# The merge stage of a streaming-encoder step: residual, embedding and first gate blocks handled in runs of 384 tokens instead of whole rows

## Chip, core and metric

One core of a Trainium2 chip runs the whole step. The metric is the device time of one execution in microseconds (us), the median of the runs. The engines are TensorE (PE in the profile, its weight loads PEld), VectorE (DVE), ScalarE (ACT), GpSimd (POOL) and SyncE (SP), whose queue issues the transfers.

## What is computed

The step is one layer over 1152 tokens, 1024 of a prompt and 128 of eight samples. Only its end is touched by the change:

```
mix = concat(oA * silu(zA), oB * silu(zB)) @ w_out        # samples: oB gets its per-head RMSNorm here
h   = x + RMSNorm_post(mix)
y   = h + sigmoid(h @ w_gate) * RMSNorm_ple(p @ w_ple)
```

w_out and w_gate are 1024 x 1024, w_ple is 256 x 1024, all in fp32. Every fp32 operand of the two large products is split into a high and a low part (fp32r), and each product is made of three passes (high x high, high x low, low x high). The product with w_ple is made directly in fp32.

## The kernel before

The stages before (projection, two attentions, the samples' attention with its gates) are the same in both kernels. The function `merge` is the last stage. Tensors lie feature-major: 8 blocks of 128 features (index j or k) by 1152 tokens, and the tokens are cut into NCH = 3 runs of 384 (index n); the samples' 128 tokens are at the end of the third run. A PSUM accumulator `acc[s]` has three banks, one for each run, and there are two of them; `small` has two banks for sums.

The work has three parts, each of 8 output blocks: the product with w_out (blocks 0 to 7), the embedding `embed` (p @ w_ple, blocks 8 to 15) and the gate (h @ w_gate, blocks 16 to 23).

Each engine has one queue, written out by hand:

- At the stage's beginning ACT squares the samples' attention output (L1627), makes high parts of whole rows of 1152 (L1631), and DVE makes the low parts (`low`, L1796). The samples' sub-norm goes PE sums (L1765), DVE mean (L206), ACT root (L210), DVE diagonal (L1806), PE spread (L1761), DVE scaling and gating (L1812, L1816). PE does the sums first, then the first block of w_out; its first matmul waits for a whole row's high and low part.
- Weights: SP loads a block of 512 KB, ACT makes its high part (`high`, L1618), POOL its low part (`low`, L1694). There are two slots.
- DVE takes each w_out block out of PSUM (L1842), ACT squares it (L1624), DVE adds the squares up (L1824, L1827). PE sums over features (`statistics`, L1748), DVE and ACT make the reciprocal root, PE spreads it to all partitions (`to_all`, L1757), DVE keeps it in `rms` (L1837).
- Then DVE scales whole rows of mix (L1848); the residual is added by DVE for rows 0 and 2 (L1853) and by POOL for the other six (L1703); ACT makes the high part of h (L1664), DVE the low part (L1796).
- PE in the meantime multiplies the embedding (L1741, w_ple lies in the weights' slots); ACT moves its blocks out of PSUM into `mix` as rows of mix come free (L1646, L1654, L1657). The eight embedding blocks end before the first gate block begins.
- The embedding's own norm: ACT squares `mix` again, DVE adds, PE sums within the second gate block (before its k = 5) and spreads within the third (before its k = 2). ACT's sigmoids of gate blocks (L1682, the last one by runs, L1686) and weight splits alternate; DVE does scale, product with the sigmoid, and sum (L1863, L1870, L1872); SP stores.

Of the kernel before, what the change touches and what calls it, by code (L numbers as in the profile page):

```python
# [1508 lines left out]
def merge(nc, w_slot, z_sample, xT, pT, w_out, w_gate, w_ple, yT, qo, ident, ones, g_sub, g_post, g_ple):  # L1509
# [5 lines left out]
    PLE0, GATE0, END = NB, 2 * NB, 3 * NB  # L1515
    with ExitStack() as ctx:
# [5 lines left out]
        w_raw, w_hi, w_lo = weight_slots(mk, w_slot)  # L1522
        work = [mk.sb(f"work{s}", [P, TOK]) for s in range(2)]
# [22 lines left out]
        normed, h_by_dve, h_by_pool = mk.sem("normed"), mk.sem("h_by_dve"), mk.sem("h_by_pool")  # L1546
# [3 lines left out]
        def split_count(j):  # L1550


            return j if j < PLE0 else j - GATE0 + NB

        def loads_of_slot(j):

            here = j // 2 + 1 if j < PLE0 else NB // 2 + 1 + (j >= GATE0) * ((j - GATE0) // 2 + 1)
            return here - (j % 2 == 0 if j < PLE0 or j >= GATE0 else j < PLE0 + NB // 2)

        BY_DVE = (0, 2)  # L1560

        def wait_h(eng, j):
            if j in BY_DVE:
                eng.wait_ge(h_by_dve, 1 + BY_DVE.index(j))
            else:
                eng.wait_ge(h_by_pool, sum(i not in BY_DVE for i in range(j + 1)))

        def ple_weights(j):

            return w_raw[j // 4][:].rearrange("p (b k) c -> p b k c", k=PKT)[:, j % 4]  # L1570
# [4 lines left out]
        def _(sp):  # L1575
            sp.dma_start(w_raw[1][:], w_out[1]).then_inc(w_in[1], 16)
            for j in range(2, 4):
                if j > 2:
                    sp.wait_ge(w_lo_done, split_count(j - 2))
                sp.dma_start(w_raw[j % 2][:], w_out[j]).then_inc(w_in[j % 2], 16)  # L1580
# [4 lines left out]
            for j in range(4, NB):  # L1585
                sp.wait_ge(w_lo_done, split_count(j - 2))
                sp.dma_start(w_raw[j % 2][:], w_out[j]).then_inc(w_in[j % 2], 16)
            for r in range(2):
                sp.wait_ge(w_lo_done, split_count(NB - 2 + r))
                sp.dma_start(w_raw[r][:].rearrange("p (b k) c -> p b (k c)", k=PKT),  # L1590
                             w_ple[4 * r:4 * r + 4].rearrange("b p k c -> p b (k c)")).then_inc(w_in[r], 16)
            for r in range(2):
                sp.wait_ge(product, PLE0 + 4 * r + 4)
                sp.dma_start(w_raw[r][:], w_gate[r]).then_inc(w_in[r], 16)
# [5 lines left out]
            for j in range(2, NB):  # L1600
                sp.wait_ge(w_lo_done, split_count(GATE0 + j - 2))
                sp.dma_start(w_raw[j % 2][:], w_gate[j]).then_inc(w_in[j % 2], 16)
                if j >= 4:
                    store_y(j - 4)
# [8 lines left out]
        def _(act):  # L1613
            def high(j):
                act.wait_ge(w_in[j % 2], 16 * loads_of_slot(j))
                if j >= 2:
                    act.wait_ge(product, j - 1 if j < PLE0 or j >= GATE0 + 2 else NB)
                act.activation(w_hi[j % 2][:], w_raw[j % 2][:], ACT.Copy).then_inc(w_hi_done, 1)  # L1618
# [7 lines left out]

            act.activation(work[0][:, 0:BH * P].rearrange("p (h t) -> p h t", h=BH), sample_o,  # L1627
                           ACT.Square).then_inc(sub_squared, 1)
            for k in range(KT):
                act.wait_ge(gated, 1 if k < AG else 2)  # L1630
                act.activation(a_hi[:, k, :], qo[:, k, :], ACT.Copy).then_inc(a_hi_done, 1)  # L1631
                if k == 0:
                    sub_norm.scalar(act)
                if k == AG - 1:
                    high(1)
# [4 lines left out]
            for j in range(NB - 2, NB):  # L1640
                act.wait_ge(mix_out, j + 1)
                square(j, 0)
            for j in range(2):
                act.wait_ge(product, PLE0 + j + 1)
                act.wait_ge(added, NB - 1 + j)
                act.activation(by_runs(work[j][:]), acc[j][:, :, 0:RUN], ACT.Copy).then_inc(ple_out, 1)  # L1646
                if j == 0:
                    mix_norm.scalar(act)

            def take_ple(j):  # L1650
                wait_h(act, j)
                if j < 2:
                    act.wait_ge(ple_out, 2)
                    act.activation(mix[:, j, :], work[j][:], ACT.Copy).then_inc(ple_moved, 1)  # L1654
                else:
                    act.wait_ge(product, PLE0 + j + 1)
                    act.activation(by_runs(mix[:, j, :]), acc[j % 2][:, :, 0:RUN], ACT.Copy).then_inc(ple_out, 1)  # L1657

            for j in range(NB):
                if j == 1:  # L1660
                    take_ple(2)
                if j != 2:
                    take_ple(j)
                act.activation(a_hi[:, j, :], x[:, j, :], ACT.Copy).then_inc(h_hi_done, 1)  # L1664
                if j == NB // 2:
                    high(GATE0)
            high(GATE0 + 1)
            act.wait_ge(ple_out, NB)
            act.wait_ge(ple_moved, 2)
            for j in range(NB):  # L1670
                square(j, NB)
            ple_norm.scalar(act)

            for j in range(GATE0, END):
                i = j - GATE0
                act.wait_ge(product, j + 1)
                if i < 2:
                    act.wait_ge(added, 2 * NB)
                else:
                    act.wait_ge(ple_gated, i - 1)  # L1680
                if j < END - 1:
                    act.activation(by_runs(work[j % 2][:]), acc[j % 2][:, :, 0:RUN], ACT.Sigmoid).then_inc(sigmoid, 1)  # L1682
                else:
                    for n in range(NCH):
                        act.wait_ge(product, j + 1 + n)
                        act.activation(run(work[j % 2][:], n), acc[j % 2][:, n, 0:RUN], ACT.Sigmoid).then_inc(sigmoid, 1)  # L1686
                if j + 2 < END:
                    high(j + 2)

        @block.gpsimd  # L1690
        def _(pool):
            def low(j):
                pool.wait_ge(w_hi_done, split_count(j))
                pool.tensor_tensor(w_lo[j % 2][:], w_raw[j % 2][:], w_hi[j % 2][:].bitcast(F32),  # L1694
                                   ALU.subtract).then_inc(w_lo_done, 1)

            for j in range(1, NB):
                low(j)
            pool.wait_ge(x_in, 16 * KT)
            for j in range(1, NB):  # L1700
                if j not in BY_DVE:
                    pool.wait_ge(normed, j + 1)
                    pool.tensor_tensor(x[:, j, :], x[:, j, :], mix[:, j, :], ALU.add).then_inc(h_by_pool, 1)  # L1703
                if j == NB // 2 + 1:
                    low(GATE0)
            for j in range(GATE0 + 1, END):
                low(j)

        @block.tensor
        def _(pe):  # L1710
            def free_banks(j):

                if j >= GATE0 + 2:
                    pe.wait_ge(sigmoid, j - GATE0 - 1)
                elif j >= PLE0 + 2:
                    pe.wait_ge(ple_out, j - PLE0 - 1)
                elif j >= 2:
                    pe.wait_ge(mix_out, j - 1)

            def multiply(j, parts=(), between={}):  # L1720
                if j > 0:
                    pe.wait_ge(w_lo_done, split_count(j))
                free_banks(j)
                for k in range(KT):
# [4 lines left out]
                    for n in range(NCH):  # L1729
                        last = three_passes(pe, acc[j % 2][:, n, 0:RUN], w_hi[j % 2][:, k, :], w_lo[j % 2][:, k, :],  # L1730
                                            run(a_hi[:, k, :], n), run(a_lo[:, k, :], n),
                                            start=(k == 0), stop=(k == KT - 1))
                last.then_inc(product, 1)

            def embed(j):
                i = j - PLE0
                pe.wait_ge(w_in[i // 4], 16 * loads_of_slot(j))
                free_banks(j)
                for k in range(PKT):
                    for n in range(NCH):  # L1740
                        last = pe.matmul(acc[j % 2][:, n, 0:RUN], ple_weights(i)[:, k, :], run(p_emb[:, k, :], n),  # L1741
                                         start=(k == 0), stop=(k == PKT - 1))
                last.then_inc(product, 1)
# [18 lines left out]

            pe.wait_ge(sub_squared, 1)
# [211 lines left out]
```

## Time and profile before

| | |
|---|---|
| time, median of 3 runs | 861.43 us (859.52 to 863.58) |
| the profiled execution | 859.36 us, span from first to last instruction 857.6 us |
| mean granted TensorE clock | 0.974 of full speed |
| PE busy | 796.6 us (93%) |
| DVE, ACT, POOL busy | 415.4, 332.4, 191.2 us |
| share of PE in the chain that ended last | 25% of the span |

Times in rows are counted from the span's start. A timeline row gives start, duration, engine, line, operation, output <- inputs, tile shapes, count, and in brackets how long the engine had been idle and who ended that. Consecutive alike instructions are merged into one row (x24). Busy times of neighbours on one engine can overlap by about 0.1 us, as an instruction starts before the one ahead has left the engine. The stage `merge` begins at 592.6 us. One PE matmul of the program on plain fp32 operands shows as two records.

### The profile page before, as it was taken

What the parts mean: (1) busy time and instruction counts of PE and PEld (TensorE: products, weight loads), DVE (VectorE), ACT (ScalarE), POOL (GpSimd) and SP (SyncE); (2) the same over time, 40 slices, a digit from 0 to 9 for tenths busy, and PEclk for the clock granted to TensorE, in tenths of its full rate; (3) what the DMA queues carried; (4) which work ended last, traced back from release to release, by engine and by line L of the source; (5) the groups of instructions that cost most, each with busy time, mean ns of one, the idle gap of its engine ahead of it and who ended that gap; (6) DMA issues with size and microseconds to landing.
All of it is one profiled execution on the core that took longest, in us unless ns stands there. A gap on an engine that the chain in (4) does not pass through costs nothing. (4 is left out here: it accounts for less than half of the span.)

```text
span 857.6 us, 13113 instructions
## 1 busy us (share of the span) xinstructions
PE 796.6 (93%) x5207; PEld 711.0 (83%) x5207; DVE 415.4 (48%) x971; ACT 332.4 (39%) x679; POOL 191.2 (22%) x165
## 2 busy tenths in 40 slices
PE   5999999999988989788879999997999998899998
PEld 5999999999975657655569989996999984598998
DVE  6743231010038889589762223223423338966553
ACT  7421011100006878699764433445312114462111
POOL 0121121221211000145452322222221103812220
PEclk9999999999997999979999999998999999999999
DMA  8143333203002000193036677741811100102201
GB/s 331 50 151 128 121 127 140 77 25 108 0 9 66 2 1 1 35 361 115 1 122 231 236 269 260 269 163 50 324 31 45 50 1 24 49 25 105 105 39 73
DMA packets 35993, 92.58 MB, mean 108 GB/s; under 512 B 4696, under 2 KB 13912, under 8 KB 33752
## 3 DMA queue, kind: packets, MB, share of 16 engines
q1 hardware_dynamic: 33488, 82.23, 26.8%
q10 hardware_dynamic: 2448, 9.57, 3.0%
q8 instruction: 38, 0.62, 0.3%
q14 instruction: 19, 0.16, 0.1%
HBM read 76.13 MB, written 16.58 MB: 108 GB/s over the span
## 5 line engine op out<-in xcount | busy, mean ns | idle before, releaser
L233 PE MATMUL in_acc<-in_x_hi,w_hi 128*128 128x384 f32 x216 | 74.2, 344 | 8.6 <-DVE in_x_lo L427 8.6
L234 PE MATMUL in_acc<-in_x_lo,w_hi 128*128 128x384 f32 x216 | 73.7, 341 | 0.0
L235 PE MATMUL in_acc<-in_x_hi,w_lo 128*128 128x384 f32 x216 | 73.7, 341 | 0.0
L233 PE MATMUL in_acc<-in_x_hi,in_w_hi 128*128 128x384 f32 x216 | 73.3, 339 | 0.0
L233 PE MATMUL mrg_acc<-mrg_a_hi,w_hi 128*128 128x384 f32 x192 | 67.2, 350 | 6.3 <-issue 3.0
L235 PE MATMUL in_acc<-in_x_hi,in_w_lo 128*128 128x384 f32 x216 | 73.0, 338 | 0.0
L234 PE MATMUL in_acc<-in_x_lo,in_w_hi 128*128 128x384 f32 x216 | 72.8, 337 | 0.0
L234 PE MATMUL mrg_acc<-mrg_a_lo,w_hi 128*128 128x384 f32 x192 | 65.5, 341 | 0.0
L235 PE MATMUL mrg_acc<-mrg_a_hi,w_lo 128*128 128x384 f32 x192 | 65.5, 341 | 0.0
L842 ACT ACTIVATE ahead_ring<-ahead_ring,diff_nmax 128x1024 f32<-128x1024 f32 (+7 forms) x64 | 49.0, 769 | 40.4 <-DVE diff_nmax L799 40.0
L233 PE MATMUL mrg_acc<-mrg_a_hi,mrg_w_hi 128*128 128x384 f32 x192 | 64.2, 334 | 0.0
L235 PE MATMUL mrg_acc<-mrg_a_hi,mrg_w_lo 128*128 128x384 f32 x192 | 64.1, 334 | 0.0
L234 PE MATMUL mrg_acc<-mrg_a_lo,mrg_w_hi 128*128 128x384 f32 x192 | 64.1, 334 | 0.0
L473 DVE SCALAR_TENSOR_TENSOR qo<-in_acc,plane 128x1152 f32<-128x1152 f32 x8 | 10.9, 1358 | 91.4 <-PE in_acc L235 91.4
L741 PE MATMUL diff_score<-plane,qo 64*128 64x512 f32 (+3 forms) x192 | 43.8, 563 | 9.9 <-DVE diff_nmax L790 5.0
L233 PEld LDWEIGHTS in_acc<-in_x_hi,w_hi 128*128 128x128 f32 x216 | 41.1, 190 | 8.7 <-issue 8.6
L463 DVE TENSOR_TENSOR plane<-in_acc,plane 128x1152 f32<-128x1152 f32 x9 | 12.2, 1356 | 68.2 <-PE in_acc L235 68.2
L323 ACT ACTIVATE in_w_hi<-plane 128x1024 fp32r<-128x1024 f32 x9 | 9.6, 1061 | 91.1 <-PE in_acc L235 76.6
L233 PEld LDWEIGHTS mrg_acc<-mrg_a_hi,w_hi 128*128 128x128 f32 x192 | 37.2, 194 | 8.0 <-issue 5.9
L369 POOL TENSOR_TENSOR w_lo<-w_raw,w_hi 128x1024 fp32r<-128x1024 f32 x8 | 19.2, 2395 | 108.3 <-ACT w_hi L323 108.3
L1842 DVE COPY mrg_mix<-mrg_acc 128x1152 f32<-128x1152 f32 x8 | 10.9, 1358 | 66.0 <-PE mrg_acc L235 66.0
L233 PEld LDWEIGHTS in_acc<-in_x_hi,in_w_hi 128*128 128x128 f32 x216 | 41.1, 190 | 0.1
(250 smaller groups left out, 1979.7 us busy)
## 6 DMA issues: line engine op xcount, KB each, us to landing
ahead_ring<-kb_cache SPq DMA_DIRECT2D x16, 1024.0 KB, 7.2
ahead_ring<-vb_cache SPq DMA_DIRECT2D x16, 1024.0 KB, 8.3
qo<-xT SPq DMA_DIRECT2D x16, 576.0 KB, 7.5
w_raw<-w_in SPq DMA_DIRECT2D x11, 512.0 KB, 4.1
plane<-w_in SPq DMA_DIRECT2D x9, 512.0 KB, 3.6
h_scratch<-qo SPq DMA_DIRECT2D x8, 576.0 KB, 5.2
plane<-h_scratch SPq DMA_DIRECT2D x8, 576.0 KB, 15.2
yT<-mrg_mix SPq DMA_DIRECT2D x7, 576.0 KB, 2.8
```

The costliest lines, as they stand in the source:

```text
L233: pe.matmul(out, w_hi, x_hi, start=start, stop=False)
L234: pe.matmul(out, w_hi, x_lo, start=False, stop=False)
L235: return pe.matmul(out, w_lo, x_hi, start=False, stop=stop)
L323: act.activation(w_hi[j % 2][:], w_raw[j % 2], ACT.Copy).then_inc(w_hi_done, 1)
L369: pool.tensor_tensor(w_lo[j % 2][:], w_raw[j % 2], w_hi[j % 2][:].bitcast(F32), ALU.subtract).then_inc(w_lo_done, 1)
L463: dve.tensor_tensor(by_runs(to), acc_runs(r), by_runs(rms), ALU.mult).then_inc(evacuated, 1)
L473: dve.scalar_tensor_tensor(out=by_runs(qo[:, k, :]), in0=acc_runs(j % 2), scalar=-SCALE, in1=by_runs(rms), op0=ALU.mult, op1=ALU.mult).the ...
L741: last = pe.matmul(score[m][:, c:c + n], qo[rows, BH + h, t * P:(t + 1) * P], kT[rows, h + 1, c:c + n], start=True, stop=True)
L842: act.activation(prob[i % 4][:, m, 0:n], prob[i % 4][:, m, 0:n], ACT.Exp, scale=-1.0, bias=nmax[i % 2][:, m:m + 1], accum_out=norm[i % 2][ ...
L1842: dve.tensor_copy(by_runs(mix[:, j, :]), acc[j % 2][:, :, 0:RUN]).then_inc(mix_out, 1)
```

## The change

Beginning: the high and low parts of the attention output are made in pieces (one feature block by one run, 384 tokens), run after run. PE multiplies the first run of block 0 ahead of the samples' sums, then the second run of block 0 and the first of block 1, then the spread, and the third runs of both blocks last. Transfers of x wait for the third run's low parts.

Residual: DVE scales, adds and splits pieces of a run at a time; POOL adds nothing any more. ACT's high parts of h are pieces too. `rms` is kept run by run.

Embedding: 24 pieces with a PSUM bank each; w_ple gets room of its own (one tile of z and one new tile), so that the slots hold gate weights already. Six pieces are held in `work` and moved later, then four more.

Gate: blocks 0 and 1 are multiplied run by run between the embedding pieces. Sigmoids go to the room of p. The embedding's sums stand before k = 7 of the third gate block, its spread before k = 4 of the fourth. ACT takes the first gate block's sigmoid ahead of the squares and the second's behind them.

The diff's core:

```diff
+    HELD = 12
+    SPARE = 2 * NCH
+    BANK_LATE = (2, 4, 5, 1, 2, 5, 2, 5, 5, SPARE, 5, SPARE)
...
+        order = (embeds(0, 15) + [("gate", 0, 0), ("gate", 1, 0)] + embeds(15, 16) + [("gate", 0, 1), ("gate", 1, 1)]
+                 + embeds(16, 20) + [("gate", 0, 2)] + embeds(20, PIECES) + [("gate", 1, 2)])
...  SP
             for k in range(KT):
-                sp.wait_ge(a_lo_done, k + 1)
+                sp.wait_ge(a_lo_done, 2 * KT + k + 1)
                 sp.dma_start(x[:, k, :], xT[:, k, :]).then_inc(x_in, 16)
...  ACT, beginning
+            for e in range(KT):
+                a_high(e)
             act.activation(work[0][:, 0:BH * P].rearrange("p (h t) -> p h t", h=BH), sample_o,
                            ACT.Square).then_inc(sub_squared, 1)
+            high(1)
+            for e in range(KT, 2 * KT):
+                a_high(e)
+            sub_norm.scalar(act)
+            for e in range(2 * KT, 3 * KT):
+                act.wait_ge(gated, 1 if e - 2 * KT < AG else 2)
+                a_high(e)
...  ACT, behind the product with w_out
+            for e in range(6):
+                hold(e)
+                if e == 0:
+                    high(GATE0 + 1)
+                if e == 2:
+                    mix_norm.scalar(act)
+            for e in range(NB):
+                h_high(e)
+                if e < 6:
+                    move(e)
+                else:
+                    take(e)
+                if NB + e < HELD:
+                    hold(NB + e)
+            for e in range(NB, 2 * NB):
+                h_high(e)
+                if e < HELD:
+                    move(e)
+            for e in range(HELD, 2 * NB):
+                take(e)
+            for e in range(2 * NB, PIECES):
+                h_high(e)
+                if e >= 21:
+                    take(e - 5)
+            take(19)
+            high(GATE0 + 2)
+            for e in range(20, PIECES):
+                take(e)
...
+            gate(0)
             for j in range(NB):
                 square(j, NB)
+                if j == 3:
+                    high(GATE0 + 3)
+            gate(1)
             ple_norm.scalar(act)
+            for i in range(2, NB):
+                gate(i)
+                if GATE0 + i + 2 < END:
+                    high(GATE0 + i + 2)
...  POOL
-                    pool.tensor_tensor(x[:, j, :], x[:, j, :], mix[:, j, :], ALU.add).then_inc(h_by_pool, 1)
...  PE
+            first_blocks(0, 0)
             pe.wait_ge(sub_squared, 1)
...
+            first_blocks(0, 1)
+            first_blocks(1, 0)
+            spread_sub()
+            first_blocks(1, 1)
+            first_blocks(0, 2)
+            first_blocks(1, 2)
...
+            multiply(GATE0 + 2, between={7: lambda: statistics(1)})
+            multiply(GATE0 + 3, between={4: lambda: to_all(1)})
...  DVE
+            for idx in range(PIECES):
+                n, j = divmod(idx, NB)
+                if j == 0:
+                    keep(0, n)
+                    dve.wait_ge(rms_done, n + 1)
+                dve.scalar_tensor_tensor(out=piece(mix, idx), in0=piece(mix, idx), scalar=g_post[:, j:j + 1],
+                                         in1=run(rms[:], n), op0=ALU.mult, op1=ALU.mult).then_inc(normed, 1)
+                if idx >= 1:
+                    residual(idx - 1)
+                if idx >= 3:
+                    h_low(idx - 3)
```

Names used: `hold(e)` copies embedding piece e from its bank to `work`, `move(e)` from there to `mix`, `take(e)` from its bank to `mix` directly; `h_high(e)` and `h_low(e)` make the parts of piece e of h, `residual(e)` adds x. Piece e is feature block e mod 8 of run e // 8, and lies in bank e mod 6 for e below 12, later in `BANK_LATE[e - 12]`. `early_gate(i, n)` (in `order`: ("gate", i, n)) is run n of gate block i, in bank 3 i + n; it waits until the last embedding piece in that bank has been held or taken, and for i = 0 before each k for piece 8 n + k of h.

## Rows read from the trace of the kernel before

**Rows 1.** The page, first part: busy time, share of span, instructions.
```profile
PE 796.6 (93%) x5207; PEld 711.0 (83%) x5207; DVE 415.4 (48%) x971; ACT 332.4 (39%) x679; POOL 191.2 (22%) x165
```
**Rows 2.** Stretches: length, busy PE, PEld, DVE, ACT, POOL; PEclk, DMA share, GB/s.
```profile
596.16:602.30 6.14, 6.14 (x16) 5.11 (x17) 5.13 (x12) 4.09 (x4) 1.97 (x1) 0.50 0.11 44
625.20:699.90 74.70, 74.70 (x432) 74.70 (x432) 23.14 (x11) 12.32 (x11) 11.99 (x5) 1.00 0.11 36
723.80:733.50 9.70, 9.67 (x24) 5.32 (x24) 9.70 (x5) 6.11 (x6) 7.35 (x2) 0.82 0.00 1
745.93:749.20 3.27, 3.27 (x11) 3.27 (x11) 3.27 (x2) 0.95 (x1) 3.24 (x1) 0.51 0.39 158
436.62:440.00 3.38, 2.88 (x14) 2.30 (x15) 3.17 (x5) 3.38 (x10) 2.12 (x2) 1.00 0.00 0
```
**Rows 3.** Who PE waited for, whole span: us, times, longest.
```profile
PE mrg_acc L1741 <- ACT mrg_mix L1657: 4.7, 3, 3.4
...
PE mrg_acc L233 <- issue: 3.0, 1, 3.0
PE smp_acc L233 <- DVE split L1370: 2.9, 1, 2.9
...
PE mrg_acc L233 <- POOL w_lo L1694: 1.5, 1, 1.5
```
**Rows 4.** Timeline of the stage's beginning: ACT, DVE, PE.
```profile
592.65 0.63 ACT L1627 ACTIVATE mrg_work<-qo 128x512 f32<-128x512 f32 x1 [1.52 <-PEq L1143]
...
594.66 1.36 DVE L1796 TENSOR_TENSOR mrg_a_lo<-qo,mrg_a_hi 128x1152 fp32r<-128x1152 f32 x1
...
596.16 0.66 PE L233 MATMUL mrg_acc<-mrg_a_hi,w_hi 128*128 128x384 f32 x1 [1.78 <-DVE mrg_a_lo L1796]
...
625.22 1.36 DVE L1842 COPY mrg_mix<-mrg_acc 128x1152 f32<-128x1152 f32 x1 [11.12 <-PE mrg_acc L235]
```
**Rows 5.** Timeline: single instructions on 384 or 512 columns, ACT and DVE.
```profile
577.65 0.49 ACT L1458 ACTIVATE smp_swish<-smp_acc 128x384 f32<-128x384 f32 x1
578.04 0.45 ACT L1482 ACTIVATE qo<-smp_mixed 64x64 f32<-64x64 f32 x2
...
471.40 0.55 DVE L1375 TENSOR_TENSOR smp_swish<-smp_acc,smp_swish 128x384 f32<-128x384 f32 x1
...
601.20 0.75 DVE L1812 SCALAR_TENSOR_TENSOR qo<-qo,mrg_gain_sub,mrg_small 128x512 f32<-128x512 f32 x1 [0.82 <-PE mrg_small L1761]
```
**Rows 6.** DMA issues of 590 to 640 us: count, size, us to landing.
```profile
qo<-xT SPq DMA_DIRECT2D x8, 576.0 KB, 7.4
```
**Rows 7.** Timeline of PE behind the product with w_out.
```profile
704.24 2.17 PE L1748 MATMUL mrg_small<-consts,mrg_total 128*128 128x1 f32 x18 [0.31 <-DVE mrg_total L1827]
...
710.23 2.43 PE L1757 MATMUL mrg_small<-mrg_total,consts 128*128 128x384 f32 x6
712.49 7.90 PE L1741 MATMUL mrg_acc<-mrg_p_emb,w_raw 128*128 128x384 f32 x24
```
**Rows 8.** Timeline of DVE in the same stretch.
```profile
711.07 1.20 DVE L1837 COPY mrg_rms<-mrg_small 128x384 f32<-128x384 f32 x2 [1.46 <-PE mrg_small L1757]
...
716.09 2.74 DVE L1848 SCALAR_TENSOR_TENSOR mrg_mix<-mrg_mix,gain,mrg_rms 128x1152 f32<-128x1152 f32 x2
...
718.93 3.59 DVE L1853 TENSOR_TENSOR qo<-qo,mrg_mix 128x1152 f32<-128x1152 f32 x1
```
**Rows 9.** Timeline of the embedding's norm and the next weight split.
```profile
752.73 2.21 ACT L1624 ACTIVATE mrg_work<-mrg_mix 128x1152 f32<-128x1152 f32 x2
...
758.12 8.67 DVE L1827 TENSOR_TENSOR mrg_total<-mrg_total,mrg_work 128x1152 f32<-128x1152 f32 x6 [1.23 <-ACT mrg_work L1624]
...
770.28 1.28 ACT L1682 ACT_TABLE_LOAD   x1
771.57 1.14 ACT L1682 ACTIVATE mrg_work<-mrg_acc 128x1152 f32<-128x1152 f32 x1
...
773.73 2.36 POOL L1694 TENSOR_TENSOR w_lo<-w_raw,w_hi 128x1024 fp32r<-128x1024 f32 x1 [18.05 <-ACT w_hi L1618]
```

More of the change, by code:

```diff
@@ L1522, in merge @@
         w_raw, w_hi, w_lo = weight_slots(mk, w_slot)
+        ple_half = [z_sample, mk.sb("ple_w", [P, SEQ])]
+        swish = [p_emb[:, s, :] for s in range(2)]
         work = [mk.sb(f"work{s}", [P, TOK]) for s in range(2)]
@@ L1555, in loads_of_slot, with piece @@
[L1555 to L1566, printed above, removed]
+        def piece(tensor, e):
+            return run(tensor[:, e % NB, :], e // NB)
@@ new lines, in held, with bank_of, bank, taken @@
+        def held(e):
+            slot = e % NB
+            return run(work[slot // NCH][:], slot % NCH)
+        def bank_of(e):
+            return e % (2 * NCH) if e < HELD else BANK_LATE[e - HELD]
+        def bank(b):
+            return small[:, 1, 0:RUN] if b == SPARE else acc[b // NCH][:, b % NCH, 0:RUN]
+        def taken(e):
+            return TAKEN.index(e) + 1
+        def moved(e):
+            return MOVED.index(e) + 1
+        def embeds(first, last):
+            return [("ple", e) for e in range(first, last)]
@@ new lines, in merge, with after, gate_done, last_in_bank @@
+        order = (embeds(0, 15) + [("gate", 0, 0), ("gate", 1, 0)] + embeds(15, 16) + [("gate", 0, 1), ("gate", 1, 1)]
+                 + embeds(16, 20) + [("gate", 0, 2)] + embeds(20, PIECES) + [("gate", 1, 2)])
+        def after(what):
+            return NB + order.index(what) + 1
+        def gate_done(i):
+            return after(("gate", i, NCH - 1)) if i < 2 else NB + len(order) + i - 1
+        def last_in_bank(b, before):
+            users = [w[1] for w in order[:before] if w[0] == "ple" and bank_of(w[1]) == b]
+            return users[-1] if users else None
@@ L1613, in _, with high @@
         def _(act):
[L1614 to L1618, printed above, removed]
+            def high(q):
+                act.wait_ge(w_in[q % 2], 16 * ((q + 1) // 2))
+                if q >= GATE0 + 2:
+                    act.wait_ge(product, gate_done(q - GATE0 - 2))
+                elif q >= 2:
+                    act.wait_ge(product, q - 1)
+                act.activation(w_hi[q % 2][:], w_raw[q % 2][:], ACT.Copy).then_inc(w_hi_done, 1)
             def square(j, counted):
@@ L1624, in square, with a_high @@
                 act.activation(work[j % 2][:], mix[:, j, :], ACT.Square).then_inc(squared, 1)
+            def a_high(e):
+                act.activation(piece(a_hi, e), piece(qo, e), ACT.Copy).then_inc(a_hi_done, 1)
+            for e in range(KT):
+                a_high(e)
             act.activation(work[0][:, 0:BH * P].rearrange("p (h t) -> p h t", h=BH), sample_o,
                            ACT.Square).then_inc(sub_squared, 1)
[L1629 to L1635, printed above, removed]
+            high(1)
[5 more added lines that the diff above has]
+                a_high(e)
             for j in range(2, NB):
@@ L1659, in _ @@
[L1659 to L1669, printed above, removed]
+            act.wait_ge(mix_out, NB - 1)
+            square(NB - 2, 0)
+            high(GATE0)
@@ new lines, in _, with hold, move @@
+            act.wait_ge(mix_out, NB)
+            square(NB - 1, 0)
+            def hold(e):
+                act.wait_ge(product, after(("ple", e)))
+                if e < NB:
+                    act.wait_ge(added, NB - 1 + e // NCH)
+                else:
+                    act.wait_ge(ple_moved, moved(e - NB))
+                act.activation(held(e), bank(bank_of(e)), ACT.Copy).then_inc(ple_out, 1)
+            def move(e):
+                act.wait_ge(ple_out, taken(e))
+                act.activation(piece(mix, e), held(e), ACT.Copy).then_inc(ple_moved, 1)
@@ new lines, in take, with h_high @@
+            def take(e):
+                act.wait_ge(product, after(("ple", e)))
+                act.activation(piece(mix, e), bank(bank_of(e)), ACT.Copy).then_inc(ple_out, 1)
+            def h_high(idx):
+                act.wait_ge(h_done, idx + 1)
+                act.activation(piece(a_hi, idx), piece(x, idx), ACT.Copy).then_inc(h_hi_done, 1)
+            for e in range(6):
[3 more added lines that the diff above has]
+                if e == 2:
+                    mix_norm.scalar(act)
@@ new lines, in _, with gate @@
+            take(19)
+            high(GATE0 + 2)
+            for e in range(20, PIECES):
+                take(e)
+            def gate(i):
+                act.wait_ge(product, gate_done(i))
+                if i >= 2:
+                    act.wait_ge(ple_gated, i - 1)
+                if i < NB - 1:
+                    act.activation(by_runs(swish[i % 2]), acc[i % 2][:, :, 0:RUN], ACT.Sigmoid).then_inc(sigmoid, 1)
+                else:
+                    for n in range(NCH):
+                        act.wait_ge(product, gate_done(i) + n)
+                        act.activation(run(swish[i % 2], n), acc[i % 2][:, n, 0:RUN], ACT.Sigmoid).then_inc(sigmoid, 1)
@@ L1670, in _ @@
+            act.wait_ge(ple_out, PIECES)
+            act.wait_ge(ple_moved, len(MOVED))
+            gate(0)
             for j in range(NB):
                 square(j, NB)
+                if j == 3:
+                    high(GATE0 + 3)
+            gate(1)
             ple_norm.scalar(act)
[L1674 to L1688, printed above, removed]
+            for i in range(2, NB):
+                gate(i)
+                if GATE0 + i + 2 < END:
+                    high(GATE0 + i + 2)
@@ L1690, in _, with low @@
         @block.gpsimd
         def _(pool):
-            def low(j):
-                pool.wait_ge(w_hi_done, split_count(j))
-                pool.tensor_tensor(w_lo[j % 2][:], w_raw[j % 2][:], w_hi[j % 2][:].bitcast(F32),
+            def low(q):
+                pool.wait_ge(w_hi_done, q)
+                pool.tensor_tensor(w_lo[q % 2][:], w_raw[q % 2][:], w_hi[q % 2][:].bitcast(F32),
                                    ALU.subtract).then_inc(w_lo_done, 1)
-            for j in range(1, NB):
-                low(j)
@@ L1699, in _ @@
[L1699 to L1702, printed above, removed]
-                    pool.tensor_tensor(x[:, j, :], x[:, j, :], mix[:, j, :], ALU.add).then_inc(h_by_pool, 1)
[L1704 to L1707, printed above, removed]
+            for q in range(1, GATE0 + 2):
+                low(q)
+            for q in range(GATE0 + 2, END):
+                low(q)
@@ L1709, in _, with free_banks @@
         @block.tensor
         def _(pe):
[L1711 to L1723, printed above, removed]
+            def free_banks(q):
+                if q >= GATE0 + 2:
+                    pe.wait_ge(sigmoid, q - GATE0 - 1)
+                elif q >= 2:
+                    pe.wait_ge(mix_out, q - 1)
@@ new lines, in free_bank, with multiply @@
+            def free_bank(what, b):
+                last = last_in_bank(b, order.index(what))
+                if b == SPARE and last is None:
+                    pe.wait_ge(rms_done, 2)
+                elif last is None:
+                    pe.wait_ge(mix_out, NB - 1 + b // NCH)
+                else:
+                    pe.wait_ge(ple_out, taken(last))
+            def multiply(q, parts=(), between={}):
+                if q > 0:
+                    pe.wait_ge(w_lo_done, q)
+                free_banks(q)
@@ L1733, in multiply, with embed, early_gate @@
                 last.then_inc(product, 1)
[L1735 to L1738, printed above, removed]
+            def embed(e):
+                free_bank(("ple", e), bank_of(e))
                 for k in range(PKT):
-                    for n in range(NCH):
-                        last = pe.matmul(acc[j % 2][:, n, 0:RUN], ple_weights(i)[:, k, :], run(p_emb[:, k, :], n),
-                                         start=(k == 0), stop=(k == PKT - 1))
+                    last = pe.matmul(bank(bank_of(e)), ple_weights(e % NB)[:, k, :], run(p_emb[:, k, :], e // NB),
+                                     start=(k == 0), stop=(k == PKT - 1))
+                last.then_inc(product, 1)
+            def early_gate(i, n):
+                pe.wait_ge(w_lo_done, GATE0 + i)
+                free_bank(("gate", i, n), NCH * i + n)
+                for k in range(KT):
+                    if i == 0:
+                        pe.wait_ge(h_hi_done, NB * n + k + 1)
+                        pe.wait_ge(h_lo_done, NB * n + k + 1)
+                    last = three_passes(pe, bank(NCH * i + n), w_hi[i][:, k, :], w_lo[i][:, k, :],
+                                        run(a_hi[:, k, :], n), run(a_lo[:, k, :], n),
+                                        start=(k == 0), stop=(k == KT - 1))
                 last.then_inc(product, 1)
@@ L1761, in spread_sub, with first_blocks @@
                 pe.matmul(small[:, 1, :], ones, total[:, 0:BH * P], start=True, stop=True).then_inc(sub_spread, 1)
+            def first_blocks(j, n):
+                if j > 0:
+                    pe.wait_ge(w_lo_done, j)
+                for k in range(KT):
+                    if j == 0:
+                        pe.wait_ge(a_hi_done, KT * n + k + 1)
+                        pe.wait_ge(a_lo_done, KT * n + k + 1)
+                    last = three_passes(pe, acc[j][:, n, 0:RUN], w_hi[j][:, k, :], w_lo[j][:, k, :],
+                                        run(a_hi[:, k, :], n), run(a_lo[:, k, :], n),
+                                        start=(k == 0), stop=(k == KT - 1))
+                if n == NCH - 1:
+                    last.then_inc(product, 1)
+            first_blocks(0, 0)
             pe.wait_ge(sub_squared, 1)
@@ L1807, in _ @@
                                   ALU.mult).then_inc(sub_diag, 1)
-            low(qo, a_hi_done, 1, a_lo_done)
-            low(qo, a_hi_done, 2, a_lo_done)
+            for e in range(2 * KT, 2 * KT + AG):
+                a_low(e)
             dve.wait_ge(gain_done, 1)
@@ L1816, in _ @@
             dve.tensor_tensor(sample_o, sample_o, z[:, BH:8], ALU.mult).then_inc(gated, 1)
-            for k in range(3, KT):
-                low(qo, a_hi_done, k, a_lo_done)
+            for e in range(2 * KT + AG, 3 * KT):
+                a_low(e)
             def add(j, counted):
@@ L1827, in add, with rstd @@
                     dve.tensor_tensor(total[:], total[:], work[j % 2][:], ALU.add).then_inc(added, 1)
-            def spread_norm(norm, which):
+            def rstd(norm, which):
                 dve.wait_ge(sums, which + 1)
@@ L1834, in spread_norm, with keep, residual, h_low @@
                                       ALU.mult).then_inc(diag_done, 1)
-                for n in range(NCH):
-                    dve.wait_ge(spread, NCH * which + n + 1)
-                    dve.tensor_copy(run(rms[:], n), small[:, n % 2, 0:RUN]).then_inc(rms_done, 1)
-                dve.wait_ge(rms_done, NCH * (which + 1))
+            def keep(which, n):
+                dve.wait_ge(spread, NCH * which + n + 1)
+                dve.tensor_copy(run(rms[:], n), small[:, n % 2, 0:RUN]).then_inc(rms_done, 1)
+            def residual(idx):
+                dve.wait_ge(normed, idx + 1)
+                dve.tensor_tensor(piece(x, idx), piece(x, idx), piece(mix, idx), ALU.add).then_inc(h_done, 1)
+            def h_low(idx):
+                dve.wait_ge(h_hi_done, idx + 1)
+                dve.tensor_tensor(piece(a_lo, idx), piece(x, idx), piece(a_hi, idx).bitcast(F32),
+                                  ALU.subtract).then_inc(h_lo_done, 1)
             for j in range(NB):
@@ L1867, in _ @@
                     part = (lambda a: a) if j < NB - 1 else (lambda a: run(a, n))
-                    y, gate = part(mix[:, j, :]), part(work[j % 2][:])
+                    y, gate = part(mix[:, j, :]), part(swish[j % 2])
                     dve.wait_ge(sigmoid, j + 1 + n)
```

133 lines of the change are left out of this document (62 added, 71 removed).

## The prediction

> **What bounds the kernel now.** I read the page first: PE is busy 93% of the span [rows 1], so time can only come from stretches in which it waits or runs slowly. The stretches by stage come next: the product with w_out is closed, 432 matmuls in 74.70 us, 0.173 each, at full clock [rows 2]. So everything lies at the ends of that product. Last come the waits of PE and the timelines around them.
>
> At the stage's beginning (592.65) the first matmul comes at 596.16, behind a whole row's high and low part, and block 1 ends at 625.2 [rows 4]; of this, 6.14 us run at a granted clock of 0.50 [rows 2], the 1.2 GHz level, after an engine that had stood still. Behind the product PE waits 4.7 us for ACT's copies of the embedding (which wait for the residual additions), 3.0 us before the first gate block and 1.5 us for a split weight [rows 3], and 0.3 before the first sums [rows 7]. Two of these waits are followed by half speed: 9.70 us at 0.82 (0.18 of them lost, 1.75 us) and 3.27 us at 0.51 (1.6 us lost) [rows 2]. Losses behind the product: 0.3 + 4.7 + 3.0 + 1.5 + 1.75 + 1.6 = 12.85 us. The change neither adds nor removes a matmul, so I set its own losses against these.
>
> **The price of a piece.** ACT on 384 columns: 0.49 busy, the next instruction starts 0.39 after it [rows 5]. DVE with two tensors: 0.55 [rows 5]; scaling: 0.75 at 512 [rows 5] and 1.42 at 1152 (two in 2.74 with 0.10 overlap [rows 8]), so 0.62 at 384. With 0.08 to 0.10 of overlap: 0.52 + 0.48 + 0.48 = 1.48 us of DVE for each of 24 pieces. An embedding piece on PE is four records: 7.90 x 4 / 24 = 1.32 [rows 7]. A run of a gate block: 24 x 0.173 = 4.15; one k of a whole block: 9 x 0.173 = 1.56.
>
> **Beginning.** ACT's first piece needs nothing that comes late: 592.65 + 0.50 + 0.56 + 0.14 (from a low part's end to the matmul: 594.66 + 1.36 to 596.16 [rows 4]) = 593.85, 2.3 earlier. From there 144 matmuls (24.9), the eight records of sums (8/18 of 2.17, 0.96 [rows 7]), the spread (two records of 512 columns; 2.43 / 6 x 512 / 384 x 2, 1.1 [rows 7]) and the loss to half speed, 1.6 as after the waits of 3 us or 3.07 as in the 6.14 us of now [rows 2]: the end is 622.4 to 623.9, against 625.2. A gain of 1.3 to 2.8; I take 2.0.
>
> The sub-norm has cover: its sums stand behind the first run (about 600.8), the diagonal is ready some 5 us later, and PE reaches the spread after two more pieces (about 609). The weight's high part (1.05 us) stands between ACT's runs 0 and 1, and POOL's low part can hold DVE's second run for 2.4 us; its first piece is then ready at about 600.4, when PE asks. If that fails, 1 to 2 us. x is asked for some 4 us later: eight transfers of 7.4 us to landing [rows 6], the last about 614 instead of 610. Behind them on SP's queue stand p and blocks 4 and 5 of w_out; block 4 is split only at 635. h needs x at 712. Nothing.
>
> **Sums, spread, POOL.** The mix norm's sums wait for the same last addition (704.24 [rows 7]). The spread to all still ends near 712.5, but DVE now goes on after the first copy, 711.07 + 0.60 [rows 8], not after the third. POOL's six additions and what they do to DVE (an addition of its own takes 3.59 while POOL adds a row [rows 8]; two tensors alone take 1.36 [rows 4]) go, and DVE takes all 24 x 1.48 = 35.5 us.
>
> **Run 0: no wait.** DVE's h_low(7) ends at 711.67 + 29 operations (14.3) + one copy (0.6) + 0.9 + 0.1 = 727.6. The 0.9 is ACT standing in hold(8), behind which h_high(1) is queued, until PE has made piece 8 (712.49 + 3 x 1.32). PE reaches gate run 0 at 712.49 + 9 x 1.32 = 724.4 and its k = 7 at 728.0. The gate's weights are split long before.
>
> **Wait A, before gate ("gate", 0, 1).** PE ends embedding piece 15 at 712.49 + 10 x 1.32 + 2 x 4.15 = 734.0. The next piece wants that piece's bank, 1, and ACT takes piece 15 only behind h_high(15), which needs residual(15): 711.67 + 16 x 1.48 - 4 x 0.48 (absent at the start) + 2 x 0.6 + 0.9 + 1.1 = 736.6. High part 0.4 and takes 12 to 15 (4 x 0.39 + 0.1): 738.7. Wait 4.7, and half speed after it, 1.6. From 738.7 + 1.6 four gate runs and eight embedding pieces follow closed (27.2; run 2's h_low(23) is ready at 752.9, its gate run starts at 753.9): the third gate block starts at 767.5. What was late in the old place goes; this is late next.
>
> **Wait B, sums in the third gate block.** From the end of embedding piece 23, ACT needs take (0.5), table load (1.28 [rows 9]) and sigmoid (1.14 less overlap): 2.85. Then squares and additions, 14.06 today (752.73 to 758.12 + 8.67 [rows 9]), with a weight's high part (1.05) put between and its low part holding DVE once (0.4): 15.5. PE needs 4.15 + 7 x 1.56 = 15.05 to reach k = 7. Wait 18.35 - 15.05 = 3.3; bounds 1.3 (POOL falls between two additions, as it may) and 3.5.
>
> **Wait C, weights of the fifth gate block.** That block's high part stands behind the third's sigmoid, which waits until DVE has freed its room. From the spread's start: 2.43 + 0.60 for rms, 2.9 for scale and product of y block 0, 4.5 for sigmoid, high and low part (771.57 to 773.73 + 2.36 [rows 9]), 0.4 for POOL behind DVE: 10.9. PE: 2.3 + 4 x 1.56 = 8.5. Wait 2.4, bounds 1.5 and 3.0. Later weights are loaded behind the store of y block 0, some 10 us before PE needs them.
>
> After B and C half speed may come or not: the 3.0 before 745.93 brought it, 2.9 for a low part before 436.62 did not [rows 3], 1.00 behind it [rows 2]. 0 to 1.6 each, I take 0.8.
>
> **The Trainium skill, "ScalarE: Activation LUTs", What ACT_TABLE_LOAD costs.** The row first: the load is 1.28 and the sigmoid starts 0.01 after it [rows 9]. The page adds a drain of about 1.38 us to each switch. The change has two switches more, one of them in B's chain; by the page B is 4.7 and the time 861.9, by the row 3.3 and 860.5.
>
> **Sum.** New losses: 0.3 + (4.7 + 1.6) + (3.3 + 0.8) + (2.4 + 0.8) = 13.9, old 12.85: +1.05. Beginning -2.0. Together -0.95 on the profiled execution's 859.36: 858.4. The median of the runs lies 2.07 above that execution, so 861.43 - 0.95 = 860.5.
>
> **Rivals.**
> *Faster: the second norm's chain is quick enough.* If squares, root and first sigmoid end 3.3 and 2.4 us sooner than whole rows give, B and C and their half speed go: -7.3, 853.2. For it: before, PE met the same sums without a wait. Against: they then had a block and more of cover, now 15 us.
> *Slower: DVE's pieces don't overlap.* If each starts only when the one ahead has ended and signalled (chained additions start 1.46 apart at 1.36 busy, 8.67 for six [rows 9]), a piece costs 0.72 + 0.65 + 0.65 = 2.02, A grows by 16 x 0.54 = 8.6: 869.1. It decides from 1.81 per piece on. For it: each waits on a count. Against: a residual uses the scaling before last, and neighbours on DVE overlap [rows 8].
> *The table switch as the page has it:* 861.9.
> *The beginning doesn't do what it says:* the earlier matmuls run at half speed and fill the time that they won: 860.5 + 2.0 = 862.5.
>
> **How the numbers follow.** A measurement can tell about 0.5%, 4.3 us, from no change: under 857.1 is faster, over 865.7 slower. My forecast has 0.45, the table switch 0.04 and the empty beginning 0.05, all within: 0.54. Quick chain: 0.30 faster. DVE apart: 0.16 slower. The range goes to B and C gone and the full gain at the beginning (-8.1, 852.4, widened no further), and up to pieces of 1.72 (no overlap, 16 x 0.24 = 3.8), 0.7 less at the beginning and half speed of 1.6 after B and C (+1.6): 866.6. So 852.5 to 866.5.
>
> **What would show it.** Right: first merge matmul near 593.9; no POOL addition; PE waiting 4 to 5 us before the second run of the first gate block, released by ACT; 3 us before the second sums; a wait for POOL's low part before the fifth gate block. Wrong: no gap at A (then DVE's pitch is below 1.2, or takes run ahead), or gaps before the first gate run, or a beginning that ends block 1 as far from its start as now.

## The result and the profile after

The changed kernel takes 864.16 us (median of 20 runs) against 860.80 us of the kernel before (20 runs): a ratio of 1.0041, interval 1.0032 to 1.0051. It is slower by 3.4 us, less than the 0.5% that the prediction called no change, yet clear of noise; the prediction had 0.95 us faster. The time lies inside the predicted range, on the other side of no change. The profiled execution took 865.62 us (span 863.8), 1.5 above its median.

The waits of PE in the last stage stand where the prediction put them. View: who PE waited for, as [rows 3]; columns are us, times, longest.

```profile
PE mrg_acc L233 <- issue: 4.6, 1, 4.6
PE mrg_small L1827 <- DVE mrg_total L1938: 3.8, 2, 3.5
PE mrg_acc L233 <- DVE mrg_a_lo L1905: 3.6, 1, 3.6
PE mrg_acc L233 <- POOL w_lo L1762: 3.5, 1, 3.5
```

The first is wait A (predicted 4.7), the second B (3.5 of the 3.8; predicted 3.3), the last C (predicted 2.4, at most 3.0); the third is the stage's beginning. "issue" means that the view names no releaser; the timeline of ACT, DVE and PE gives it:

```profile
736.92 0.55 DVE L1953 TENSOR_TENSOR qo<-qo,mrg_mix 128x384 f32<-128x384 f32 x1
...
737.50 0.52 ACT L1702 ACTIVATE mrg_a_hi<-qo 128x384 fp32r<-128x384 f32 x1 [1.54 <-DVE qo L1953]
737.93 1.61 ACT L1698 ACTIVATE mrg_mix<-mrg_acc 128x384 f32<-128x384 f32 x4
...
739.65 0.66 PE L233 MATMUL mrg_acc<-mrg_a_hi,w_hi 128*128 128x384 f32 x1 [4.65 <-issue]
```

Residual 15 ends at 737.47, its high part follows, then takes 12 to 15, which end at 739.54; 0.11 later PE starts. DVE's pitch is what was worked out, 1.47 us for scaling, residual and low part (timeline of DVE, answering to [rows 8]):

```profile
719.07 0.61 DVE L1973 SCALAR_TENSOR_TENSOR mrg_mix<-mrg_mix,gain,mrg_rms 128x384 f32<-128x384 f32 x1
719.60 0.55 DVE L1953 TENSOR_TENSOR qo<-qo,mrg_mix 128x384 f32<-128x384 f32 x1
720.07 0.55 DVE L1957 TENSOR_TENSOR mrg_a_lo<-qo,mrg_a_hi 128x384 fp32r<-128x384 f32 x1
720.54 0.61 DVE L1973 SCALAR_TENSOR_TENSOR mrg_mix<-mrg_mix,gain,mrg_rms 128x384 f32<-128x384 f32 x1
```

What differs most is the clock. Stretches of the changed kernel, columns as in [rows 2] (length first, granted clock third from the end):

```profile
594.72:601.96 7.24, 7.24 (x27) 7.24 (x27) 6.91 (x11) 7.22 (x17) 2.38 (x1) 0.57 0.43 141
...
705.61:708.60 2.99, 2.99 (x9) 1.68 (x9) 2.40 (x13) 0.70 (x2) 0.70 (x1) 0.69 0.36 82
708.60:711.40 2.80, 2.80 (x8) 1.62 (x7) 0.34 (x2) 0.49 (x1) 0.00 (x0) 0.72 0.24 99
...
739.65:744.50 4.85, 4.85 (x16) 4.85 (x17) 4.85 (x11) 1.88 (x4) 0.00 (x0) 0.52 0.02 3
...
785.60:790.00 4.40, 4.40 (x18) 4.40 (x19) 2.75 (x14) 0.21 (x1) 0.00 (x0) 0.65 0.00 0
...
807.15:813.00 5.85, 5.85 (x19) 5.85 (x20) 5.82 (x3) 0.99 (x1) 2.38 (x1) 0.54 0.55 190
```

Length times (1 - clock) is the time lost: 2.3 us after A, 1.5 after B, 2.7 after C, and 0.9 + 0.8 = 1.7 behind the mix norm's sums, where PE had waited 0.3. The prediction had 1.6, 0.8, 0.8 and nothing. Losses behind the product are 0.3 + 0.2 (a wait in the spread) + 4.65 + 3.46 + 3.54 + 2.3 + 1.5 + 2.7 + 1.7 = 20.4 us against 12.85 before, 7.5 more. The stretch from the first embedding matmul to the last matmul grew by 6.9, from 153.7 (699.90 to 853.60) to 160.6 (699.24 to 859.83); where the remaining 0.6 of the sum went was not traced.

The beginning, answering to [rows 4]:

```profile
593.46 3.42 ACT L1660 ACTIVATE mrg_a_hi<-qo 128x384 fp32r<-128x384 f32 x8 [1.53 <-PEq L1143]
...
594.72 0.66 PE L233 MATMUL mrg_acc<-mrg_a_hi,w_hi 128*128 128x384 f32 x1 [3.58 <-DVE mrg_a_lo L1905]
...
624.55 1.36 DVE L1962 COPY mrg_mix<-mrg_acc 128x1152 f32<-128x1152 f32 x1 [2.80 <-PE mrg_acc L235]
```

From ACT's first instruction to block 1's copy it takes 31.1 us instead of 32.6. In this execution the stage itself began 0.8 us later than in that of before, which is not the change's.

### The profile page after: what moved, and what is told of

It reads as the page before. It is cut to its first block and busy times, and to the rows that moved or that the text cites. A ratio compares the mean times of both kernels' runs of the same rounds, so it can differ in the third digit from the quotient of the medians.

```text
span 863.8 us, 13260 instructions
## 1 busy us (share of the span) xinstructions
PE 799.0 (93%) x5207; PEld 716.7 (83%) x5207; DVE 414.7 (48%) x1041; ACT 342.8 (40%) x737; POOL 168.2 (19%) x159
## 5 line engine op out<-in xcount | busy, mean ns | idle before, releaser
L233 PE MATMUL mrg_acc<-mrg_a_hi,w_hi 128*128 128x384 f32 x192 | 69.3, 361 | 11.8 <-issue 4.6
L234 PE MATMUL mrg_acc<-mrg_a_lo,w_hi 128*128 128x384 f32 x192 | 67.8, 353 | 0.0
L235 PE MATMUL mrg_acc<-mrg_a_hi,w_lo 128*128 128x384 f32 x192 | 67.5, 352 | 0.0
L473 DVE SCALAR_TENSOR_TENSOR qo<-in_acc,plane 128x1152 f32<-128x1152 f32 x8 | 10.9, 1358 | 91.4 <-PE in_acc L235 91.4
L741 PE MATMUL diff_score<-plane,qo 64*128 64x512 f32 (+3 forms) x192 | 41.0, 532 | 12.8 <-DVE diff_part L790 5.7
L233 PEld LDWEIGHTS in_acc<-in_x_hi,w_hi 128*128 128x128 f32 x216 | 41.2, 191 | 10.6 <-issue 9.4
L1762 POOL TENSOR_TENSOR w_lo<-w_raw,w_hi 128x1024 fp32r<-128x1024 f32 x7 | 17.4, 2487 | 148.6 <-ACT w_hi L1650 148.6
L463 DVE TENSOR_TENSOR plane<-in_acc,plane 128x1152 f32<-128x1152 f32 x9 | 12.2, 1357 | 68.2 <-PE in_acc L235 68.2
L234 PEld LDWEIGHTS in_acc<-in_x_lo,w_hi 128*128 128x128 f32 x216 | 41.2, 191 | 0.1
L235 PEld LDWEIGHTS in_acc<-in_x_hi,w_lo 128*128 128x128 f32 x216 | 41.1, 190 | 0.0
```

Of the source, the lines that this page charges most:

```text
L233: pe.matmul(out, w_hi, x_hi, start=start, stop=False)
L234: pe.matmul(out, w_hi, x_lo, start=False, stop=False)
L235: return pe.matmul(out, w_lo, x_hi, start=False, stop=stop)
L463: dve.tensor_tensor(by_runs(to), acc_runs(r), by_runs(rms), ALU.mult).then_inc(evacuated, 1)
L473: dve.scalar_tensor_tensor(out=by_runs(qo[:, k, :]), in0=acc_runs(j % 2), scalar=-SCALE, in1=by_runs(rms), op0=ALU.mult, op1=ALU.mult).the ...
L741: last = pe.matmul(score[m][:, c:c + n], qo[rows, BH + h, t * P:(t + 1) * P], kT[rows, h + 1, c:c + n], start=True, stop=True)
```

## Experiments

Ratios are to the kernel before; the changed kernel's is 1.0041. Differences to the changed kernel are of these ratios, times 861 us.

**Beginning alone.** The kernel before with the new order of pieces at the beginning and nothing else of the change.

```diff
-            multiply(0, (a_hi_done, a_lo_done), {1: spread_sub})
+            first_blocks(0, 0)
...
+            first_blocks(1, 2)
```

> The kernel before with the new beginning alone (pieces of runs, the samples' sums behind the first run); everything behind the product with w_out is as before. Theory (the beginning gains what the changed kernel's trace shows, block 1 taken 31.1 us after ACT's first instruction instead of 32.6, and the whole loss lies behind the product): 1 to 2 us faster than the kernel before, first merge matmul 1.25 us after ACT's first piece. Rival (the earlier matmuls only run at half speed and fill what they won): 0, and block 1's copy 32.5 us after ACT's first instruction.

Measured: 859.76 us, ratio 0.9980 (0.9963 to 0.9998), 1.7 us faster. First matmul 1.26 us after ACT's first piece (592.94 to 594.20), block 1's copy 30.9 after it (623.88). The beginning gains, and the rest of the change loses about 5 us: 0.0041 + 0.0020 of 861.

**Wait A: piece 15 in another bank.**

```diff
-    BANK_LATE = (2, 4, 5, 1, 2, 5, 2, 5, 5, SPARE, 5, SPARE)
+    BANK_LATE = (2, 4, 5, SPARE, 2, 5, 2, 5, 5, SPARE, 5, SPARE)
```

> The changed kernel with embedding piece 15 in the spare bank instead of bank 1, so that run 1 of the first gate block need not wait until ACT has taken it. Theory (the wait of 4.6 us at that place is one for the bank, and its half speed costs 2.3 more): the gate run starts right behind piece 15 and is then paced by DVE's low parts, 1.47 us apart; the wait falls from 4.6 to about 2 in several short ones, half speed is shorter: 3 to 5 us faster than the changed kernel, so about the time before or 1 faster. Rival (DVE's chain of pieces sets that place): 0 to 1.5 us faster than the changed kernel, as the wait only moves into the gate run.

Measured: 862.13 us, ratio 1.0004 (0.9987 to 1.0021), 3.2 us faster than the changed kernel. The waits of PE now read, in the same view:

```profile
PE mrg_acc L233 <- ACT mrg_a_hi L1702: 1.2, 2, 0.7
PE mrg_acc L233 <- DVE mrg_a_lo L1957: 0.7, 1, 0.7
```

One wait of 4.65 has become three of 0.5 to 0.7, 1.9 together, at the pace of DVE's pieces. So the bank was 2.7 us of it, DVE's chain the rest. Half speed still follows (2.77 us at 0.50 from 739.73 on), though PE stood still for no more than 0.71 us at a time.

**Wait B: the sums later.**

```diff
-            multiply(GATE0 + 2, between={7: lambda: statistics(1)})
-            multiply(GATE0 + 3, between={4: lambda: to_all(1)})
+            multiply(GATE0 + 2)
+            multiply(GATE0 + 3, between={1: lambda: statistics(1), 4: lambda: to_all(1)})
```

> The changed kernel with the embedding's sums on PE moved from k = 7 of the third gate block to k = 1 of the fourth (the spread stays at k = 4 of the fourth). Theory (PE waits 3.5 us there for squares and additions, and runs 3.2 us at half speed after it): the wait falls to 0.7 or less, 4 to 5 us faster than the changed kernel. Rival (the second norm's chain is the bound, so what is won here is waited for at the fifth gate block's weights): 0 to 1 us faster, the wait for POOL's low part growing from 3.5 to 7.

Measured: 860.63 us, ratio 0.9994 (0.9975 to 1.0012), 4.0 us faster than the changed kernel. The sums no longer wait, a smaller wait shows ahead of the fourth gate block (for the second block's sigmoid, which stands behind the squares and frees that accumulator), and C is as before, not 7:

```profile
PE mrg_acc L233 <- POOL w_lo L1762: 3.5, 1, 3.5
PE mrg_acc L233 <- ACT mrg_p_emb L1738: 1.3, 1, 1.3
PE mrg_small L1827 <- DVE mrg_total L1938: 0.3, 1, 0.3
```

**Wait C: the weights ahead of the sigmoid.**

```diff
             ple_norm.scalar(act)
+            high(GATE0 + 4)
             for i in range(2, NB):
                 gate(i)
-                if GATE0 + i + 2 < END:
+                if i > 2 and GATE0 + i + 2 < END:
                     high(GATE0 + i + 2)
```

> The changed kernel with ACT's high part of the fifth gate block's weights ahead of the third block's sigmoid instead of behind it. Theory (PE waits 3.5 us for the split weights, which ACT starts late only because of its queue, and runs 5.3 us at half speed after it, 2.7 lost): the wait falls to under 0.7 (the sigmoid that frees the accumulator is ready when PE asks), 5 to 6 us faster than the changed kernel. Rival (the accumulator is what comes late, the weights hide it): 0 to 1 us faster, PE waiting 3 us for ACT's sigmoid in the same place.

Measured: 857.89 us, ratio 0.9964 (0.9948 to 0.9981), 6.6 us faster than the changed kernel and 3 faster than before. The high part runs in ACT's idle time, POOL's low part is done by 787.33, the sigmoid comes only at 798.41, and PE goes from the fourth block (ending 799.69) into the fifth without a gap. The sigmoid ends at 799.55, only 0.14 before PE asks for the accumulator that it frees; an ACT later than that would be waited for (timeline of ACT and POOL):

```profile
783.82 1.06 ACT L1650 ACTIVATE w_hi<-w_raw 128x1024 fp32r<-128x1024 f32 x1 [2.73 <-PE mrg_acc L235]
797.12 1.28 ACT L1738 ACT_TABLE_LOAD   x1 [12.24 <-DVE mrg_mix L1998]
798.41 1.14 ACT L1738 ACTIVATE mrg_p_emb<-mrg_acc 128x1152 f32<-128x1152 f32 x1
...
784.96 2.37 POOL L1763 TENSOR_TENSOR w_lo<-w_raw,w_hi 128x1024 fp32r<-128x1024 f32 x1 [12.52 <-ACT w_hi L1650]
```

**The clock alone: matmuls of no use in the three waits.** They write to the spare bank, which nobody reads then.

```diff
+            fill(24)
             early_gate(0, 1)
...
+                fill(18)
+                statistics(1)
...
+            fill(18)
             for q in range(GATE0 + 4, END - 1):
```

> The changed kernel with matmuls of no use (24, 18 and 18 of 384 columns, into the spare bank) put on PE just ahead of the three waits: the second run of the first gate block, the embedding's sums, the fifth gate block. Each takes 0.173 us, so 4.2, 3.1 and 3.1 us of waits of 4.6, 3.5 and 3.5 us are filled, and nothing else is taken away. Theory (half speed comes from PE standing still and costs 2.3 + 1.6 + 2.7 = 6.6 us in the changed kernel's trace): the waits' places stay where they were, half speed behind them is gone, 5 to 7 us faster than the changed kernel, 1 to 3 faster than the kernel before. Rival (half speed falls there anyway, as it did behind the first sums at 706 us without a wait of more than 0.3): 0 to 1 us faster, the granted clock still 0.50 behind the three places.

Measured: 858.15 us, ratio 0.9979 (0.9965 to 0.9992), 5.3 us faster than the changed kernel. The places are still set by the same work: from the mix norm's sums to the first matmul behind A it is 36.08 us (701.26 to 737.34), in the changed kernel 36.07 (703.58 to 739.65), and 0.34 to 0.51 us of each wait is left. The stretches behind the three places:

```profile
703.43:709.00 5.57, 5.57 (x14) 3.01 (x14) 2.75 (x14) 1.20 (x3) 0.56 (x1) 0.69 0.31 94
737.34:745.90 8.56, 8.56 (x49) 8.56 (x50) 8.56 (x19) 2.95 (x6) 0.00 (x0) 1.00 0.00 0
780.96:785.50 4.54, 4.54 (x28) 4.54 (x28) 2.75 (x14) 0.21 (x1) 0.00 (x0) 1.00 0.02 4
801.13:806.00 4.87, 4.87 (x28) 4.87 (x29) 4.84 (x3) 0.67 (x1) 2.67 (x1) 1.00 0.59 196
```

Full clock behind all three. The first line, behind the mix norm's sums, where nothing was filled, is at 0.69 as in the changed kernel. One trace alone would not show it, since half speed comes and goes: in this same execution the beginning ran at 1.00 too, behind its wait of 3.58, where nothing was filled either. But the mean granted clock of all ten executions with the fill is 0.978 to 0.984, that of the 20 of the changed kernel 0.964 to 0.975. So some 5 us of the changed kernel's time are half speed that comes from standing still.

**All three edits.**

> The changed kernel with all three edits together: piece 15 in the spare bank, the sums at k = 1 of the fourth gate block, the fifth block's high part ahead of the third's sigmoid. Theory (three separate waits, whose gains of 3.2, 4.0 and 6.6 us against the changed kernel add up): 12 to 14 us faster than the changed kernel, 851 to 852 us, 1.1% faster than the kernel before. Rival (they hang on one chain, the second norm's, so that the third gains less when the second is there: the third block's sigmoid, which frees the fifth block's accumulator, now comes late): 8 to 10 us faster, PE waiting 2 to 4 us for that sigmoid ahead of the fifth gate block.

Measured: 849.54 us, ratio 0.9869 (0.9846 to 0.9893): 14.8 us faster than the changed kernel, against 3.2 + 4.0 + 6.6 = 13.8 one by one. They add up, as far as intervals of some 2 us can tell. Of the changed places' waits only the 1.3 and the three short ones of A are left (the first line is the beginning), and from the spread on PE runs closed, 56.74 us at full clock (787.04 to 843.78):

```profile
PE mrg_acc L233 <- DVE mrg_a_lo L1906: 3.6, 1, 3.6
PE mrg_acc L233 <- ACT mrg_p_emb L1738: 1.3, 1, 1.3
PE mrg_acc L233 <- ACT mrg_a_hi L1702: 1.2, 2, 0.7
PE mrg_acc L233 <- DVE mrg_a_lo L1958: 0.7, 1, 0.7
```

**And the second sigmoid earlier.**

```diff
                 square(j, NB)
+                if j == 1:
+                    gate(1)
...
-            gate(1)
             ple_norm.scalar(act)
```

> The three edits, and the second gate block's sigmoid behind the second square instead of behind the eighth (with the sums moved, PE waited 1.3 us for it ahead of the fourth gate block). ACT stands idle 1.5 us in that place and the sigmoid takes 1.1. Theory: that wait of 1.3 goes and the squares end no later: 1 to 1.5 us faster than the three edits alone. Rival (the sigmoid delays the squares, and the sums come as much later): within 0.5 us of the three edits alone.

Measured: 849.79 us, ratio 0.9878 (0.9860 to 0.9896). The wait of 1.3 is gone (0.34 for the sums in its place), but five and four runs can't tell the two apart. Either beats both kernels, by 1.2 to 1.3% the one before.

## Why the prediction was right or wrong

- **Start and price of pieces: right.** 1.5 us gained in the trace, 1.7 in time, of 2.0 forecast. The difference is the half speed there: it lasted as long as before (7.24 us at 0.57, 3.1 lost), the dear end of the two bounds. That was one execution: behind the same wait of 3.58, half speed cost about 3 us in four of the eight traces with the new beginning, 1.4 to 1.6 in three (wait A, wait C, the second sigmoid) and nothing in one (the fill).
- **Run 0 without a wait, A and B: right** in place, releaser and size (4.65 for 4.7, 3.46 for 3.3). Taking B away gave 4.0 us back; moving A's bank gave 3.2, as DVE's chain kept 1.9 of the wait.
- **C: right in place, 1.14 too small and above its bound of 3.0.** The working left out the second of the two added table switches. I had one in B's chain; the other lies in C's: scale and product end at 800.78, the load runs to 802.14, and only then comes the sigmoid. The chain from the spread's start (794.90) to the end of POOL's low part (807.09) took 12.2 us for 10.9, and the load is 1.3 of it; the other terms came out as worked out.

```profile
799.42 1.36 DVE L1997 TENSOR_TENSOR mrg_mix<-mrg_mix,mrg_p_emb 128x1152 f32<-128x1152 f32 x1
...
800.86 1.28 ACT L1738 ACT_TABLE_LOAD   x1 [14.68 <-DVE mrg_mix L1997]
802.15 1.14 ACT L1738 ACTIVATE mrg_p_emb<-mrg_acc 128x1152 f32<-128x1152 f32 x1
```

- **The step that failed: "half speed may come or not ... I take 0.8" after B and C, and 1.6 after A.** It came after all three, and cost 1.5, 2.7 and 2.3: 6.5 us together, where the sum had 3.2. The fill shows that about 5 us of the time hang on it. With the sizes measured (A 4.65 + 2.3, B 3.46 + 1.5, C 3.54 + 2.7, 0.3 + 0.2 of others) the losses are 18.65, 5.8 over 12.85; less 1.7 at the beginning that is +4.1, against +3.4 measured. Of the 5 us between that and the forecast, 3.3 are half speed and 1.14 the load in C. The step weighed two waits, one with half speed behind it and one without. In the traces in which these waits kept their length, half speed never stayed away, and its cost behind one and the same wait differs. Six stretches of other runs: behind A (wait C's and wait B's run), behind B (wait C's and wait A's run), behind C (wait A's and wait B's run):

```profile
734.51:739.50 4.99, 4.99 (x17) 4.99 (x18) 4.99 (x11) 1.89 (x4) 0.00 (x0) 0.57 0.01 3
741.07:746.00 4.93, 4.93 (x17) 4.93 (x18) 4.93 (x11) 1.89 (x4) 0.00 (x0) 0.55 0.01 3
...
780.50:787.00 6.50, 6.50 (x22) 6.50 (x23) 2.75 (x14) 1.27 (x2) 2.04 (x1) 0.53 0.00 0
781.85:788.20 6.35, 6.35 (x23) 6.35 (x24) 2.75 (x14) 0.21 (x1) 0.00 (x0) 0.57 0.00 0
...
804.46:808.00 3.54, 3.54 (x12) 3.54 (x13) 3.54 (x2) 0.89 (x1) 2.42 (x1) 0.54 0.47 168
804.69:811.00 6.31, 6.31 (x21) 6.31 (x22) 6.24 (x4) 1.04 (x1) 3.61 (x1) 0.55 0.50 177
```

  By length times (1 - clock) they lost 2.1 and 2.2 behind A, 3.1 and 2.7 behind B, 1.6 and 2.8 behind C. So 1.6 was not the most that a wait could cost, and that the sum with one trace's sizes comes within 0.7 of the measured time is partly luck. What sets the cost in one execution stays open.
- **The table switch with a drain, by the Trainium skill ("ScalarE: Activation LUTs", What ACT_TABLE_LOAD costs), fell:** the load in B's chain starts 0.01 behind the end of the copy ahead of it (764.88 + 0.49), runs from 765.38 for 1.28, and the sigmoid starts at 766.68, 0.02 behind it; no drain shows.

```profile
764.88 0.49 ACT L1698 ACTIVATE mrg_mix<-mrg_small 128x384 f32<-128x384 f32 x1 [0.80 <-PE mrg_small L1807]
765.38 1.28 ACT L1738 ACT_TABLE_LOAD   x1
766.68 1.13 ACT L1738 ACTIVATE mrg_p_emb<-mrg_acc 128x1152 f32<-128x1152 f32 x1
```

- **Rivals.** The quick second-norm chain didn't come by itself, but it was the right place: B and C taken away are 10.6 of the 13.8 us. DVE's pieces overlap (1.47), so that rival fell. The beginning was not empty. The 4.3 us under which nothing was to be told from no change were too coarse: with 20 runs of each kernel the interval is about 0.8 us to either side.
- **1.7 us of the profiled execution, half speed behind the mix norm's sums, follow no new wait.** Of nine executions profiled here five show it, at a granted clock of 0.79 over the 8 us from those sums on (the changed kernel, the beginning alone, the sums later, the fill, all three edits), and four do not, at 1.00 (before, wait A, wait C, the second sigmoid earlier). Why one execution has it and another not stays open.

## What to carry to other kernels

Price a new wait of a tensor engine that is otherwise closed at its length plus the slow stretch behind it: here waits of 3.5 to 4.65 us cost 1.5 to 3.1 us more each, differently from one execution to the next, and a gain from finer pieces of 1.7 us at one end was spent three times over. When work moves earlier, walk every queue that it moves past: all three waits were orders in a queue or a choice of bank, not work; with a line or two each, C went, of B 1.3 us were left and of A 1.9. Filling a wait with matmuls of no use separates the wait from its clock.

## What had not been expected of the hardware

- Half speed behind a wait can last longer than behind the wait of 3 us before: 4.85 us at 0.52 after 4.65 of standing still, 5.85 at 0.54 after 3.54, against 3.27 at 0.51 [rows 2]. The length of the wait alone does not set it: after the 3.56 at the same place in another execution it was 3.54 at 0.54, and after the beginning's 3.58 it once did not come at all.
- Several short waits can bring it too: behind three of 0.5 to 0.7 us with matmuls between them it came in all three traces that have them (wait A, all three edits, the second sigmoid), at 0.50.
- It can begin without a wait to speak of: 0.3 us and 2 us of one-column matmuls were ahead of it behind the mix norm's sums, in five of nine executions.
- A table load can come late or early: ahead of the root it ran at 782.64 while the root waited until 785.97, but ahead of the third block's sigmoid it ran only when DVE's product had ended (800.78 to 800.86).
